# HGRN2 recurrence in a two-layer trunk: all eight decay levels placed between the input tiles, one per two tiles

## The diff under test

Sigmoids now come behind tile 8 and the logarithm and the scan behind tile 12. From tile 17 on one level follows each two tiles, levels 0 to 7, all on banks 4 to 7. Only the product between the blocks stays behind the transposes.

```diff
-IN_STREAM = 3
+IN_STREAM = 7
...
# ScalarE
-                    stream("hgrn_in", copy_to(col), 0, 3)
+                    stream("hgrn_in", copy_to(col), 0, 2)
                     act.wait_ge(evac, EVAC["hgrn_in"] + KC)
                     nc.scalar.activation(sig, fr, ACT.Sigmoid).then_inc(hg_a, 1)
                     nc.scalar.activation(kr, fr, ACT.Sigmoid, scale=-1.0).then_inc(hg_a, 1)
-                    stream("hgrn_in", copy_to(col), 3, 4)
+                    stream("hgrn_in", copy_to(col), 2, 3)
                     nc.scalar.preload_act_table_set("natural_log_exp_and_others")
                     act.wait_ge(hg_v, 1)
                     nc.scalar.activation(fr, sig, ACT.Ln).then_inc(hg_a, 1)
-                    for n in range(IN_STREAM):
-                        stream("hgrn_in", copy_to(col), 4 + n, 5 + n)
-                        level(n)
-                    stream("hgrn_in", copy_to(col), 4 + IN_STREAM)
+                    stream("hgrn_in", copy_to(col), 3, 4)
+                    evacuate = copy_to(col)
+                    for t in range(16, 32):
+                        g = FIRST["hgrn_in"] + t
+                        hi(g + 2, (t + 2) % RAW)
+                        evacuate(t, t % RAW, g)
+                        if t % 2:
+                            level(t // 2 - 8)
                     for b in range(NB * 2):
                         act.wait_ge(it_mm, b + 1)
                         nc.scalar.activation(itok[:, b // 2, 512 * (b % 2):512 * (b % 2) + 512],
                                              bank[b][:, :], ACT.Copy).then_inc(it_a, 1)
-                    for n in range(IN_STREAM, len(LEVELS) + 1):
-                        level(n)
...
# TensorE
                         if n == 0:
                             pe.wait_ge(hg_v, 3)
+                            pe.wait_ge(evac, EVAC["hgrn_in"] + 2 * KC)
...
-                    project("hgrn_in", 0, 5)
-                    for n in range(IN_STREAM):
+                    project("hgrn_in", 0, 4)
+                    for n in range(IN_STREAM + 1):
+                        project("hgrn_in", 4 + n // 2, rs=range(n % 2 * 2, n % 2 * 2 + 2))
                         level(n)
-                        project("hgrn_in", 5 + n, 6 + n)
...
-                    for n in range(IN_STREAM, len(LEVELS) + 2):
-                        if n == IN_STREAM + 1:
-                            pe.wait_ge(it_a, 4)
-                        level(n)
+                    pe.wait_ge(it_a, 4)
+                    level(IN_STREAM + 1)
```

More of the change, by code:

```diff
@@ L719, in tile_ready, with project, body @@
                     pe.wait_ge(lo_pool, POOL_LO[name] + RAW * i + r + 1)
-            def project(name, a=0, b=None):
-                def body(i):
-                    for r in range(RAW):
+            def project(name, a=0, b=None, rs=None):
+                def body(i, rs=range(RAW)):
+                    for r in rs:
                         tile_ready(name, i, r)
@@ L730, in body @@
                         split(bank[r][:, 0:T], r, True, True, name if first else None).then_inc(mm_done, 1)
+                if rs is not None:
+                    body(a, rs)
+                    return
                 b = COUNT[name] // RAW if b is None else b
```

## The computation

```python
q, f, i, g = split(h @ w_in)                       # 1024 columns each
forget = lb + (1.0 - lb) * jax.nn.sigmoid(fl)
log_f = jnp.log(forget)
k = (1.0 - lb) * jax.nn.sigmoid(-fl)
o = hgrn2_chunked(q, k, i, log_f)                  # 8 heads, 128 x 128
o = rmsnorm(o, norm_g) * jax.nn.silu(g)
return o @ w_out

# hgrn2_chunked, within a chunk (a state carries on between chunks)
bcum = jnp.cumsum(log_f, axis=1)
seg = bcum[:, :, None] - bcum[:, None, :]
decay = jnp.exp(jnp.where(mask, seg, -jnp.inf))
att = jnp.einsum('blhk,bshk,blshk->blsh', q, k, decay)
o = jnp.einsum('blsh,bshv->blhv', att, v)
```

## Where the time went without the edit

| | |
|---|---|
| time, median of 3 (lowest, highest) | 2275.22 us (2274.92, 2276.9) |
| profiled execution, its own time | 2277.54 us |
| its span | 2275.7 us |
| busy: TensorE / VectorE / ScalarE / GpSimd | 95% / 50% / 47% / 56% |
| HGRN2 input: first product / last tile's copy | 1174.48 us / 1289.71 us |
| 1310 to 1320 us: TensorE, VectorE busy | 6.21 us, 9.96 us |
| behind the stream: 4 copies of the transposes | 2.06 us |
| Silu; a load of an activation table | 1.91 us; 1.28 us |

### Profiler output for the unedited kernel

One profiled execution on the slowest core, in us unless ns is written; L12 is line 12 of the kernel. 1 busy time (PEld: TensorE's weight loads), 2 busy tenths in 40 slices (PEclk: granted clock), 3 DMA queues, 4 the chain that ended last, 5 costly groups with the idle time before them and its releaser, 6 DMA issues.

```text
span 2275.7 us, 42335 instructions
## 1 busy us (share of the span) xinstructions
PE 2154.3 (95%) x14562; PEld 1980.2 (87%) x14562; DVE 1129.8 (50%) x1857; ACT 1073.5 (47%) x1559; POOL 1264.8 (56%) x624
## 2 busy tenths in 40 slices
PE   6998899999999999999988978999999999999998
PEld 5996899999999888888878968999999988888886
DVE  5847409990002964444435651699300098444444
ACT  4643345445444444555545434544454444555453
POOL 0250668898885045555547525799888702555552
PEclk9997999999999999999999989999999999999999
DMA  4540444555563056666534313455556403565563
GB/s 147 172 133 19 149 148 157 174 167 192 187 199 106 1 176 193 193 193 194 193 119 150 110 56 130 158 167 169 182 196 200 166 1 114 192 193 193 193 193 102
DMA packets 97708, 345.66 MB, mean 152 GB/s; under 512 B 10480, under 2 KB 14064, under 8 KB 97264
## 3 DMA queue, kind: packets, MB, share of 16 engines
q1 hardware_dynamic: 94512, 340.67, 45.4%
q10 hardware_dynamic: 3136, 4.19, 0.7%
HBM read 341.68 MB, written 3.15 MB: 152 GB/s over the span
## 4 chain that ended last, share of the span: by engine, by line
PE 52%; issue 25%; POOL 21%; DVE 1%; POOLq 0%; ACT 0%; DVEq 0%; ACTq 0%
PE bank L1010 31%; POOL wlo L394 20%; PE bank L708 14%; PE bank L989 5%; PE bank L977 2%; PE bank L748 0%; DVE big L1044 0%; POOLq L398 0%; POOLq L393 0%; DVE rstd L1042 0%; DVE big L1514 0%; ACT hhi L667 0%; POOL hlo L428 0%; POOL big L412 0%; POOL big L411 0%
## 5 line engine op out<-in xcount | busy, mean ns | idle before, releaser
L394 POOL TENSOR_TENSOR wlo<-raw,whi 128x1024 fp32r<-128x1024 f32 x360 | 907.9, 2530 | 470.6 <-ACT whi L440 469.3
L708 PE MATMUL bank<-hhi,whi 128*128 128x256 f32 x3072 | 880.8, 287 | 61.1 <-DVE hlo L1054 26.4
L708 PE MATMUL bank<-hlo,whi 128*128 128x256 f32 x3072 | 876.0, 285 | 0.0
L708 PE MATMUL bank<-hhi,wlo 128*128 128x256 f32 x3072 | 875.7, 285 | 0.0
L440 ACT ACTIVATE whi<-raw 128x1024 fp32r<-128x1024 f32 x640 | 675.6, 1056 | 385.8 <-PE bank L1010 330.4
L708 PEld LDWEIGHTS bank<-hhi,whi 128*128 128x128 f32 x3072 | 597.0, 194 | 68.8 <-issue 49.9
L428 POOL TENSOR_TENSOR hlo<-big,hhi 128x256 fp32r<-128x256 f32 x256 | 352.9, 1380 | 515.5 <-ACT hhi L672 515.5
L708 PEld LDWEIGHTS bank<-hlo,whi 128*128 128x128 f32 x3072 | 596.9, 194 | 0.1
L708 PEld LDWEIGHTS bank<-hhi,wlo 128*128 128x128 f32 x3072 | 596.6, 194 | 0.0
L1510 DVE TENSOR_TENSOR wlo<-raw,whi 128x1024 fp32r<-128x1024 f32 x256 | 316.7, 1238 | 367.1 <-ACT whi L440 366.9
L1010 PE MATMUL bank<-whi,hhi 128*128 128x512 f32 x1024 | 315.4, 389 | 3.4 <-POOL hlo L428 3.4
(11 more groups left out here) (220 smaller groups left out, 1368.8 us busy)
## 6 DMA issues: line engine op xcount, KB each, us to landing
raw<-w_u SPq DMA_DIRECT2D x256, 512.0 KB, 3.4
raw<-w_v SPq DMA_DIRECT2D x256, 512.0 KB, 4.3
raw<-w_ssd_in SPq DMA_DIRECT2D x40, 512.0 KB, 3.4
raw<-w_q SPq DMA_DIRECT2D x32, 512.0 KB, 3.5
raw<-w_hgrn_in SPq DMA_DIRECT2D x32, 512.0 KB, 3.5
raw<-w_ssd_out SPq DMA_DIRECT2D x16, 512.0 KB, 3.4
raw<-w_hgrn_out SPq DMA_DIRECT2D x8, 512.0 KB, 3.5
big<-keys SPq DMA_DIRECT2D x2, 1024.0 KB, 5.5
```

What stands on the lines that cost most here:

```text
L394: nc.gpsimd.tensor_tensor(wlo[:, r, :, :], raw[:, r, :, :], whi[:, r, :, :].bitcast(F32), ALU.subtract).then_inc(lo_pool, 1)
L708: ins = nc.tensor.matmul(out, w[:, r, k, :], h[:, k, :], start=start and n == 0, stop=stop and n == 3 * KC - 1, **kw)
```

## Measured

New time over old: 1.0026, so close to no change.

The changed kernel takes 2282.57 us (median of 8 runs, 2281.83 to 2287.96), the kernel before 2276.83 us (8 runs). The ratio is 1.0026, with a 95% interval of 1.0017 to 1.0035: slower by some 5.7 us, where 3.5 us less was predicted. The profiled execution took 2282.82 us, its span is 2281.0 us.

The account below looks back on a forecast made before the run. TensorE was taken to set the pace inside the input stream, VectorE behind it. Moving levels gains 14 us, four waits cost 10.5 us, so 3.5 us saved: 2271.8 us, 8 times in 10 between 2267 and 2276.

Parts of the forecast that it names:

- the levels' own matmuls: In the input stream: four levels moved ahead of the last tile put it off by 4 x 3.57 = 14.3 us.
- The place of the gain: Behind the last tile: five levels leave the 40.05 us tail, about 12 us stay, 14 us gained without new waits.
- The 14 us without waits: Whole stage: the gain from moving levels 3 to 7 among the tiles if no new waits arose, 14 us.
- The pattern of the waits: Levels in the stream: level 1 waits about 2.6 us, level 2 not, level 3 again; four waits, 10.5 us.
- Their reason: VectorE's merge ends 11.33 us after its level's Exp began; a 1.22 us multiply takes 3.40 us beside GpSimd's subtraction.
- the sum: Whole stage: 14 us gained less 10.5 us for four waits, net 3.5 us saved.
- The fourth wait: Last of the four waits for a merge in the stream, counted like the others; together 10.5 us.
- the slow way of the prediction: Each level: GpSimd holds a second VectorE operation by 2.2 us; four waits of 4.8 us, 2280 us; slower given 0.07.
- The stop at the sigmoids: In the input stream: the stops at the Sigmoids and scan move ahead by four tiles and keep their size.

## Looking back

### Why the prediction was wrong

A level is a chain: VectorE's exponents, ScalarE's Exp, VectorE's two multiplies, 32 products on TensorE, VectorE's merge into the attention matrix. The prediction held that moving the levels between the tiles gains 14 us, that TensorE then waits four times for a merge, 2.6 us each, and that nothing else changes: 3.5 us saved.

The main cause of the slowdown: between the tiles a level needs the whole merge of the level before, since all share four banks, and TensorE, which had no such wait in the stream before, now stands still for 12.2 us before levels 1, 3, 5 and 7 and runs at a lower clock behind two of these stops. The end of the kernel's recurrence, behind the last input tile, did get 20.4 us shorter, but the last tile came 24.8 us later, and only 14.3 us of that were the levels' own matmuls, as foreseen; three waits (7.2 us), the slow level 3 (1.6 us) and a longer stop at the sigmoids (1.6 us) make up nearly all the rest. With the wait split by bank and nothing else changed, the waits fell to 4.9 us and the kernel took 2274.68 us (0.9983 of the kernel before, against 1.0026 with the change).

What held:

- The place of the gain. The 14 us without waits are an estimate, and no run was without them; but the run with the wait split by bank is faster than the kernel before although 4.9 us of waits are left in it.
- The pattern of the waits, before every second level, and the size of three of them: 2.6 us was predicted, 2.40, 2.38 and 2.42 us were measured.
- Their reason. A VectorE multiply of two operands took 3.38 us beside GpSimd's subtraction and 1.22 us without it. With that subtraction cut to an eighth it took 1.48 us, and the three waits fell below 0.5 us. The Trainium skill, in "GPSIMD Engine Reference", section Specifications, says that GpSimd shares its SBUF interfaces with VectorE and that VectorE instructions with two SBUF inputs contend with it; the trace agrees, with 3.38 against 1.22 us.

What failed, in the order of the sum (9.6 us between the 3.5 us saved that were predicted for the stage and its 6.1 us more in the trace):

- TensorE's clock was left out of the sum: a wait was counted at its own length and no more. Level 3 took 5.44 us and level 7 took 6.46 us, against 3.81 us for a level at the full clock: 4.3 us. The granted clock was 0.61 at the end of level 3 and 0.50 at the start of level 7, and a level that followed a tile without a stop took 3.74 us. The price stood in the trace of the kernel before: behind the stream, levels behind stops of 2.65 and 3.10 us took 5.47 and 5.46 us. With matmuls that nobody reads put into the waits, both levels took 3.84 us and the kernel took 2279.85 us, by the ratios some 3.4 us less than with the change. "TensorE: Matmul & The Clock Gate" of the Trainium skill, section HAM oscillation, says that a TensorE that waits long enough between bursts begins the next one at the cold clock; the trace agrees for the longest stop, 5.04 us before level 7. Of the three stops of 2.38 to 2.42 us the clock fell behind one alone, the one before level 3.
- The products for o, behind the levels, were slower by 1.6 us too (5.6 us from the first matmul to the last square's start before, 7.3 us after), at a clock of 0.81 in 1334 to 1343 us against 1.00 before. TensorE stood still for 3.66 us ahead of them, 1.27 us before. The run with the filled waits had the same 3.66 us there and took 8.1 us for these products, so this part does not come from the waits for the merges.
- The fourth wait was taken to be as long as the others. It was 5.04 us, 2.4 us more than forecast. The exponents of level 7 are four operations instead of two, and one of 0.69 us took 2.84 us beside a subtraction of GpSimd: 5.02 us from 1311.91 us on, against 2.87 us in the kernel before. The merge of level 6 and the Exp of level 7 came later by that. This is the slow way of the prediction, a second operation held by 2.2 us, but in one level only.
- The stop at the sigmoids was said to keep its size. It grew by 1.6 us: between the copies of the tile before the sigmoids and the fourth tile behind them lay 15.19 us instead of 13.55 us. TensorE idled 2.02 us instead of 1.88 us there, and the tile behind the stop ran at a granted clock of 0.67 instead of 1.00, so most of this is the clock again. The early sigmoids alone, with the levels as before, gave a ratio of 1.0003 (0.9994 to 1.0013), which allows 1.6 us and allows none.

These add up to 4.3 + 1.6 + 2.4 + 1.6 = 9.9 us, against the 9.6 us that the forecast of the stage was off; the first three waits, 0.2 us shorter each than forecast, take 0.6 us back. So the step that failed is the price of a stop: some 7 of the 9.6 us are a slower clock, which the sum put at nothing.

What stays open: a run without any of GpSimd's subtractions near level 7 was not made, so the 5.04 us there are explained from the rows alone. Why the clock falls behind one stop of 2.4 us and not behind another was not tested, and neither was the slow clock in the products for o.

### What to carry to other kernels

Work that is moved from a tail into a stream bound by TensorE has to fit there as a chain and not only by its busy time: the period had room for two tiles and a level in 9.33 us, but from a level's Exp to the end of its merge it was 11.3 us. Wait for the buffer that is needed next and not for the whole set: one wait per bank instead of one for four was worth 9.8 us. Price a stop of TensorE at its own length and, as a possible cost, a slow stretch behind it (here 1.6 to 2.7 us behind two stops of four), and look at the last step of a series by itself, since its operations may differ.

### What the runs showed of the hardware

- Three stops of equal length (2.40, 2.38 and 2.42 us) before the same 32 matmuls gave 3.81, 5.44 and 3.81 us: the clock fell behind one of them only. The same stop filled with matmuls (0.17 us left) gave 3.84 us.
- Of VectorE's operations in the levels of the stream only the second multiply was held by GpSimd (3.38 to 3.42 us), but for the exponents of level 0 (3.18 and 3.40 us) and of level 7; the operations of the same size before and after it took 1.21 to 1.23 us, and the merge, which reads PSUM, 2.54 to 2.63 us, in the tail of the kernel before 2.54 to 2.59 us.
- One kernel, the one with the early sigmoids alone, had times in two groups 5 us apart on one chip, and the profiled execution of the longer group shows a lower clock in three places.
